# Two model blocks in one kernel: where attention places its leading parts and fed pieces, where row products stand, and who makes a pair of norm values

**Profile.** How to read it: one execution, slowest core, us unless ns; L and a number is a source line. 1 busy time by engine, 2 the same in 40 slices (tenths; PEclk the granted TensorE clock), 3 DMA queues, 4 the chain that set the end, 5 groups by cost and what they waited for, 6 DMA issues and landing times.

```text
span 1596.8 us, 23819 instructions
## 1 busy us (share of the span) xinstructions
PE 1539.1 (96%) x9443; PEld 1269.3 (79%) x9443; DVE 934.2 (59%) x1315; ACT 671.9 (42%) x1051; POOL 327.1 (20%) x267
## 2 busy tenths in 40 slices
PE   6999989999999999999989999999999999999998
PEld 3775458988888888874689999788988978898896
DVE  2645535445444456855456667788644667874356
ACT  2445433412212212535453333554545646455463
POOL 1226510100000000416200000321244211205431
PEclk9999999999999999999999999999999999999999
DMA  8536752232332332338645555545533455453332
GB/s 311 178 101 234 272 133 79 80 106 84 101 105 79 105 105 80 99 99 322 168 149 183 187 185 166 180 158 179 164 97 115 137 174 164 154 185 110 119 128 95
DMA packets 168991, 234.22 MB, mean 147 GB/s; under 512 B 8976, under 2 KB 116536, under 8 KB 168768
## 3 DMA queue, kind: packets, MB, share of 16 engines
q1 hardware_dynamic: 168896, 232.90, 45.1%
HBM read 231.83 MB, written 1.05 MB: 146 GB/s over the span
## 4 chain that ended last, share of the span: by engine, by line
PE 85%; DVE 7%; ACT 2%; POOL 2%; issue 2%; DMA 1%; SPq 0%; POOLq 0%; DVEq 0%; ACTq 0%
PE psum L718 23%; PE psum L720 23%; PE psum L719 23%; PE psum L993 3%; PE psum L1026 3%; PE psum L733 3%; PE psum L1013 2%; PE psum L998 1%; DVE wl L1701 1%; DMA raw<-in_w_ada 1%; POOL work L2428 1%; PE psum L853 1%; PE psum L921 1%; ACT wh L1301 1%; DVE smax L1993 1%
## 5 line engine op out<-in xcount | busy, mean ns | idle before, releaser
L1701 DVE TENSOR_TENSOR wl<-raw,wh 128x2048 fp32r<-128x2048 f32 (+1 forms) x170 | 385.9, 2270 | 248.6 <-ACT wh L1595 149.5
L718 PE MATMUL psum<-hTh,wh 128*128 128x256 f32 (+1 forms) x1376 | 427.9, 311 | 5.3 <-DVE hTl L1809 4.6
L719 PE MATMUL psum<-hTl,wh 128*128 128x256 f32 (+1 forms) x1376 | 423.0, 307 | 0.0
L720 PE MATMUL psum<-hTh,wl 128*128 128x256 f32 (+1 forms) x1376 | 423.0, 307 | 0.0
L718 PEld LDWEIGHTS psum<-hTh,wh 128*128 128x128 f32 x1376 | 262.2, 191 | 21.5 <-issue 5.3
L719 PEld LDWEIGHTS psum<-hTl,wh 128*128 128x128 f32 x1376 | 262.4, 191 | 12.9
L720 PEld LDWEIGHTS psum<-hTh,wl 128*128 128x128 f32 x1376 | 262.3, 191 | 12.5
L1595 ACT ACTIVATE wh<-raw 128x2048 fp32r<-128x2048 f32 x62 | 118.8, 1917 | 364.5 <-PE psum L720 364.5
L1301 ACT ACTIVATE wh<-raw 128x2048 fp32r<-128x2048 f32 (+2 forms) x108 | 202.4, 1874 | 113.2 <-PE psum L720 102.0
L2428 POOL TENSOR_SCALAR work<-work,share 128x256 f32<-128x256 f32 (+4 forms) x118 | 174.0, 1486 | 289.1 <-DVE share L2009 289.0
L718 PE MATMUL psum<-wh,hTh 128*128 128x512 f32 (+3 forms) x576 | 222.1, 386 | 9.4 <-DVE hTl L1809 6.1
(11 more groups left out here) (185 smaller groups left out, 1835.4 us busy)
## 6 DMA issues: line engine op xcount, KB each, us to landing
raw<-in_w_in SPq DMA_DIRECT2D x54, 1024.0 KB, 5.0
raw<-in_w_ada SPq DMA_DIRECT2D x48, 1024.0 KB, 5.5
raw<-in_w_gate SPq DMA_DIRECT2D x22, 1024.0 KB, 5.2
raw<-in_w_up SPq DMA_DIRECT2D x22, 1024.0 KB, 5.1
raw<-in_w_down SPq DMA_DIRECT2D x22, 1024.0 KB, 4.8
raw<-in_w_in SPq DMA_DIRECT2D x16, 768.0 KB, 4.3
raw<-in_w_out SPq DMA_DIRECT2D x8, 1024.0 KB, 4.9
raw<-in_w_out SPq DMA_DIRECT2D x16, 384.0 KB, 7.8
```

The lines of the kernel that those rows point to most:

```text
L718: pe.matmul(o, left[0], right[0], start=first, stop=False)
L719: pe.matmul(o, left[0], right[1], start=False, stop=False)
L720: return pe.matmul(o, left[1], right[0], start=False, stop=last)
L1701: dve.tensor_tensor(wl[:, w % SPLIT, 0:m], raw[:, u % RING, 0:m], wh[:, w % SPLIT, 0:m].bitcast(F32), ALU.subtract).then_inc(lo_ready, 1)
```

**Old kernel.**

- measured time, median of 3: 1598.54 us (1597.82 to 1601.15)
- profiled execution, own time: 1598.63 us
- its span: 1596.8 us
- PE busy: 1539.1 us (96%)
- DVE, ACT, POOL busy: 934.2, 671.9, 327.1 us
- share of PE in the chain that ended last: 85%
- PE waits for DVE hTl (L1809): 10.7 us, 8 times
- PE waits for ACT four (L1464): 3.5 us, 2 times
- PE waits for DVE wl (L1701): 2.7 us, 6 times
- DMA, 730 to 750 us (layer 1 attention): 315 GB/s, share 0.88
- PE waits for DVE adar (L1719), 108 to 232 and 700 to 783 us: 0.9 us in each
- PE waits for DVE hTl (L1847), 995 to 1112 us: 0.7 us, once

**Task.**

```python
def first_block(x, c, ctx, ...):                       # 2 layers
    for l in range(DEPTH):
        sh1, sc1, gt1, sh2, sc2, gt2 = adaln(c, w_ada[l], b_ada[l])      # silu(c) @ w_ada: 1024 x 6144
        h = rms_norm(x, g_mix[l]) * (1 + sc1) + sh1                      # the same for ctx
        ... = mixer_inputs(h, w_in[l], ...)
        o = concat([global_attention(...), fourier_mix(fb), window_attention(...)])
        x = x + gt1 * (o @ w_out[l])
        x = x + gt2 * swiglu(rms_norm(x, g_ffn[l]) * (1 + sc2) + sh2, w_gate[l], w_up[l], w_down[l])
        # ctx gets the same treatment in layer 0
    return rms_norm(x, g_final)

def hybrid_layer(x, norm_g, w_in, ...):                # second block, 2 layers
    proj = rmsnorm(x, norm_g) @ w_in                                     # 1024 x 8388
    ya = moba_attention(...) * silu(a_g); yb = dsa_attention(...) * silu(b_g)
    yc = dilated_mixture(...) * silu(c_g)
    merged = gates[0] * (ya @ w_br_a) + gates[1] * (yb @ w_br_b) + gates[2] * (yc @ w_br_c)
    return x + merged @ w_out
```

**Modification.** Four things move. `paced` takes a new number `sparse`: among the first 8 slots of a first-block attention only every other one may take a piece, and the rest is spread evenly over what is left. ScalarE calls `split_ahead` for the leading parts at the end of an attention step in place of its start, except around second-block steps with three turns, where it is right behind `keep_turned`; VectorE's first one there comes one step later. In layer 0 of the second block, `rows_normed` and the cast of the masks stand in block 7 of the projection in place of block 1, the cast first. In the first FFN norm of layer 0, ScalarE also makes the values of pair 2, into slot 0 of `hval`.

```diff
+def work_slots(n_work, n_slots, sparse):
+    free = list(range(1, sparse, 2)) + list(range(sparse, n_slots))
+    return [free[-(-(n + 1) * len(free) // n_work) - 1] for n in range(n_work)]
+
-def paced(work, n_work, n_slots):
+def paced(work, n_work, n_slots, sparse):
+    at = set(work_slots(n_work, n_slots, sparse))
     for k in range(n_slots):
-        if (k + 1) * n_work // n_slots > k * n_work // n_slots:
+        if k in at:
             next(work)
         yield
 
-def slot_of(n, n_work, n_slots):
-    return -(-(n + 1) * n_slots // n_work) - 1
+def slot_of(n, n_work, n_slots, sparse):
+    return work_slots(n_work, n_slots, sparse)[n]
...
         def from_act(step, l, s):
+            if (step, l, s) == ("norm1b", 0, 0):
+                return (1, 2, 3)
             return (3,) if (step, l, s) == ("norm1", 1, 0) else (1, 3)
+
+        def value_slot(kk):
+            return hval[:, (0, 1, 0, 2)[kk], :]
...
             done = slot_of(ada_slots(l) - 1, *beside_slots(l)) // 2 + 1
-            return {done: (1, 1), (done + 2 if second is None else second): (2, 0)}
+            return {done: (1, 1), done + 2: (2, 0)} if second is None else {done + 1: (1, 1), second: (2, 0)}
...
-            return ada_slots(l) + 2 * n_four(l), 2 * (6 * len(tiles_of(l)) + 4) - 3 * l
+            return ada_slots(l) + 2 * n_four(l), 2 * (6 * len(tiles_of(l)) + 4) - 3 * l, 8
...
                 for i in range(len(steps) + behind):       # ScalarE, attention
-                    if i in splits_at:
-                        ahead, lift = splits_at[i]
-                        passed[0] += lift
-                        split_ahead(ahead)
+                    wide_turns = second and 0 <= i - lag < len(steps) and steps[i - lag]["turns"] == 3
                     if 0 <= i - lag < len(steps):
                         keep_turned(i - lag)
+                    if wide_turns:
+                        split_ahead()
                     if i < len(steps):
                         probs(i)
...
-                    if second:
+                    if i in splits_at:
+                        ahead, lift = splits_at[i]
+                        passed[0] += lift
+                        split_ahead(ahead)
+                    if second and not (0 <= i + 1 - lag < len(steps) and steps[i + 1 - lag]["turns"] == 3):
                         split_ahead()
...
                         if kk in from_act(step, l, s):     # ScalarE, norm
                             if s and kk in from_act(step, l, 0):
                                 act.wait_ge(hT_ready, row0 + rows_place(step, l, 0, kk))
+                            if kk == 2:
+                                act.wait_ge(hT_ready, row0 + rows_place(step, l, s, 0))
                             for x in range(2):
                                 k = 2 * kk + x
-                                act.activation(hval[:, 1 + kk // 2, SEQ * x:SEQ * x + SEQ],
+                                act.activation(value_slot(kk)[:, SEQ * x:SEQ * x + SEQ],
...
                         if kk in from_act(step, l, s):     # VectorE, norm
-                            slot = hval[:, 1 + kk // 2, :]
+                            slot = value_slot(kk)
...
                         if t == 1 and not first:           # VectorE, projection, blocks without q and k
                             n_used[0] += 1
                             split_ahead()
-                            if b == 1 and l == 0:
-                                rows_normed()
-                                dve.wait_ge(masks_loaded, 16)
-                                own(dve.tensor_copy(masks2r[:, :, :, :], masks2), masks_rounded)
+                        if (b, t, l) == (7, 0, 0):
+                            dve.wait_ge(masks_loaded, 16)
+                            own(dve.tensor_copy(masks2r[:, :, :, :], masks2), masks_rounded)
+                            rows_normed()
                         if b >= 7:
                             next(picks)
```

**Predicted.** TensorE was taken to bound the kernel, busy 1539.1 of 1596.8 us, so only waits and slow clock could give time back. Terms -3.3 - 3.0 - 1.0 - 0.5 - 0.9 - 1.6 + 2.9 + 0.5 = -6.9 us gave 1591.6 us, range 1587 to 1597.

**Effect.** New time over old: 0.9985, so close to no change.

The changed kernel takes 1596.28 us (median of 20 runs, 1593.62 to 1601.01) against 1598.6 us before (20 runs, 1596.89 to 1602.13). The ratio is 0.9985, 95% interval 0.9979 to 0.9991: about 2.4 us faster. The profiled execution has a span of 1594.4 us, PE busy 1538.2 us.

A forecast was written before the change was run, and what follows sets the result against it.

The forecast's parts named there:

- layer 0's attention: First attention of layer 0: wait for w_out, TensorE's idle (-3.3 us), half clock (-3.0 us) and start waits (-0.5 us) go.
- the second block's attentions: The second attention of each layer: no change, 0 us.
- the projection's term: Second projection, layer 0: row products and mask cast move from block 1 to block 7, -1.6 us and +2.9 us.
- +2.9 us for block 7: Second projection, layer 0: moved pieces stand ahead of the next wl, VectorE comes about 2.9 us late, +2.9 us.
- -1.6 us for block 1: Second projection, layer 0: TensorE's waits of 0.91 us for wl and 0.7 us for hTl go, -1.6 us.
- The 3.0 us for the half clock: End of layer 0's first attention: 6.00 us at clock 0.50 after the idle takes 3.0 us at full clock, -3.0 us.
- Starts of the attentions: First logits of both first-block attentions: 0.9 us adar waits go, shorter filler gives some back, -0.5 us each, -1.0 us.
- The 0.5 us set aside for slower loads: Later attention steps: denser pieces ask more of loads already at 315 GB/s, +0.5 us.
- Layer 1's attention end: End of the first-block attention in layer 1: the later leading part gains about 0.5 us.
- First FFN norm: First FFN norm: ScalarE makes pair 2's values, so VectorE's 1.00 us tensor_scalar ahead of hTl goes, -0.9 us.

**Why the change gave 2.4 us where 7 us were forecast.**

**The main cause.** The changed kernel takes 1596.28 us against 1598.6 us (ratio 0.9985, 0.9979 to 0.9991), because two parts of the change nearly cancel. One moves ScalarE's leading parts (its rounded copies of the next weights, which it can only make once their load has landed) from the start to the end of steps of the first block's attention. It is worth about 5 us: alone on the kernel before it gives the ratio 0.9969 (0.9958 to 0.9981), and taken out of the changed kernel it costs 5.9 us. The other moves two pieces of VectorE's work, the cast of the masks and the row products, from block 1 to block 7 of the second block's first projection. It costs 3.9 to 4.5 us: put back alone, the kernel takes 1592.39 us in place of 1596.28, and alone on the kernel before it gives 1602.86 us against 1598.34 (ratio 1.0029, 1.0019 to 1.004). The smaller parts were seen in traces only.

The forecast was -6.9 us. The direction was right and 1596.28 us lies inside the forecast range of 1587 to 1597 us, but the size was off threefold. Two terms were mis-sized, by 3.3 us (the projection) and by 2.5 us (layer 0's attention). Part of this was made up by luck: 1.0 us at launch, which the change does not touch, and 0.7 us in the second block's attentions, put at nothing.

**The step that failed: the projection's term, +1.3 us net.** It was made of +2.9 us for block 7 and -1.6 us for block 1; the traces show +4.42 and +0.13 us.

- The wait itself was well sized. The forecast said VectorE would be about 2.9 us late in block 7; the trace shows 3.12 us. 4.35 us were put in front of VectorE's remainder of the weights (wl), which had 1.23 us of room (4.35 less 3.12). With the cast alone there (1.22 us) TensorE waits for nothing, so the wait is the inserted work less the room.
- What follows the wait was left out. The granted clock is 1.00 before the 3.12 us of idle and 0.50 (1.2 GHz) for about 3 us behind it; the first product takes 0.69 us. The stretch is 4.42 us longer, 1.3 us more than the wait. The same prediction had charged 3.0 us for just such a fall in the attention. The Trainium skill, page "TensorE: Matmul & The Clock Gate", section "What's actually happening", says that the engine's own activity decides between the two clocks; by that rule the trace agrees, with 0.50 here and behind the 3.28 us of idle in the attention before, though one idle of 3.1 us in another run had no fall behind it.
- The -1.6 us from block 1 did not show. The 0.91 us wait for wl did vanish. But the 0.7 us wait for hTl stood at 1008 us, in front of block 0, and the row products ran at 1036 us: moving them could not remove it. It went to 1.4 us in the changed kernel, because TensorE's work in front of it ran at full clock there (1.09 us) and at half before (1.97 us). And the half clock behind it lasted longer, from 1001.9 to about 1007 us in place of 1008.1 to about 1011.7 us: some four more products 0.43 us apart and not 0.23, an estimate of 0.8 us, which eats the 0.91 us. This is the clock and not the change: with the row products and the cast put back, the same program up to there, it did not fall, and the stretch took 91.93 us against 92.85, with two waits of 0.9 us present. So early placement costs 0.9 us at most. That wait needs the cast in block 1: with the cast alone in block 7 and the row products in block 1, TensorE waits for wl in neither place, and the kernel takes 1591.55 us (ratio 0.9953, 0.9935 to 0.9971).

**The largest gain was named rightly and sized too high: -6.8 us forecast for layer 0's attention, 4.26 us shown.** The forecast was that ScalarE waits 3.8 us for w_out at the head of a step with TensorE's next input behind it, and that the idle of 3.28 us and 6 us of half clock behind it would go. They went: the product that reads the first Fourier evacuation has no idle before it, and the granted clock is 1.00 in 210 to 230 us. But other waits grew, and all idles of this stretch together only fell from 7.0 to 6.4 us. The leading parts cost ScalarE 1.9 us each wherever they stand. The second one now stands in front of a Fourier copy: the copy's input is ready at 218.06 us and it begins at 218.78 us, and TensorE waits 1.69 us for the remainder made from it. Its waits for such remainders are 2.7 us in all, where 0.4 us stood before. The 3.0 us for the half clock came from one execution: in another trace of the same instructions it lasted 3.3 us and not 6.0, and this attention took 116.51 us and not 117.45. With two more traces of the changed one, 113.26 and 114.80 us, the gain of a pair of traces lies anywhere from 1.7 to 4.3 us. ScalarE takes its list in strict order, as the Trainium skill states ("PSUM — Partial Sum Buffer", section "Engine vs sequencer instructions"); the trace agrees, with 5.53 us of waiting for a load in front of ready work in the kernel that put the leading parts back at the start.

**Starts of the attentions: -1.0 us forecast, nothing measurable.** Feeding the first pieces only into every other slot removed the 0.9 us waits for adar. It brought a wait of 0.46 us and one of 0.93 us where 0.49 us stood (layer 0), and one of 0.82 us (layer 1), for other inputs. Paced evenly, with all else changed, the kernel takes 1595.6 us, ratio 0.9984 (0.9974 to 0.9993). The 0.5 us set aside for slower loads was not needed in layer 1: no wait for w_ada there, at 350 GB/s from 730 to 750 us. In layer 0 that wait went from 1.0 to 1.3 us.

**Layer 1's attention end, -0.5 us.** The move is worth more there: 68.59 us became 66.35 us with it alone. The sparse pace took 1.5 us of it back: 67.79 us with it, 66.33 us without.

**First FFN norm, -0.9 us.** Shown in the trace: the wait for hTl went from 1.91 to 0.88 us, and the stretch is 0.67 us shorter. This too was not run by itself.

**The second block's attentions, 0.** The traces show 0.4 to 0.5 us less in each layer: a 1.03 us wait fell to 0.31 us, which is put down to `keep_turned` coming ahead of the leading part, and a wait for GpSimd's probabilities grew by 0.3 us. The kernel with the leading parts of the first block moved alone shows the 0.3 us more as well, and still waits 1.03 us. This too was not run by itself.

**What to carry to other kernels.**

Where engines take their lists in order, put work that may wait for a load behind the work that another engine needs next; here that alone gave 5 us. Before moving work to a quieter place, measure the room in front of the next awaited result there (1.23 us in block 7), not the mean busy share, and move no more than fits. Price an idle of TensorE of about 3 us with the half clock behind it as well, in the new place as in the old one: of the eight idles of 3.1 to 3.4 us behind the launch phase in all the traces of this case, seven had it.

**What the runs showed of the hardware.**

The half clock is not the same in every execution of the same instructions. The changed kernel and the one with the row products and the cast put back have the same program up to the second block. Both have an idle of 1.69 us near the end of layer 0's attention; in the first the Fourier products behind it take 1.98 us, in the second 3.54 us. Timeline and windows of TensorE, the second kernel:

```profile
220.27 3.54 PE L1080 MATMUL psum<-dftL,vals 128*128 128x512 f32 x4 [1.69 <-DVE hTl L2085]
```

```profile
220.00:222.00 2.00, 1.73 (x3) 0.64 0.07 20
222.00:224.00 2.00, 2.00 (x7) 0.51 0.00 0
```

That attention takes 114.80 us in one trace and 113.19 us in the other. A fall can thus follow a short idle, and a stretch of a single trace is uncertain by 1.6 us for this alone. The Trainium skill says the same of the clock at the start of a kernel ("TensorE: Matmul & The Clock Gate", section "What's actually happening"): the number of slow matmuls varies between runs of one kernel. The length of the slow stretch varies too: the idle of 3.28 us before the change was followed by 6.0 us at half clock, while the kernel before with the row products and the cast late, with an idle of 3.38 us in front of the same Fourier product, was back at full clock about 3.3 us after it. At the head of the second block, where TensorE idles 0.96, 1.81 and 0.7 to 1.4 us in short order, the first product runs at half clock in five of the eight traces and at full clock in three. And in layer 1's attention, with the leading parts at the start of the steps, an idle of 3.1 us was followed by no fall at all:

```profile
771.00:773.00 2.00, 0.00 (x0) 1.00 1.06 225
773.00:776.00 3.00, 2.12 (x16) 1.00 1.07 253
```
